# Groups of 3, 6, 6, 7 chunks in the feed-forward networks of an encoder step, with block splits respread and one weight split on GpSimd

### What is the reference?

```python
D_MODEL, D_FF, SEQ, DEC_BATCH, DEC_SEQ = 1024, 2816, 512, 8, 16

def swiglu(h, w_gate, w_up, w_down):
    return (jax.nn.silu(h @ w_gate) * (h @ w_up)) @ w_down

for layer in range(2):
    x = x + 0.5 * swiglu(rms_norm(x, norm_g[layer, 0]), ...)
    x = x + mixer(rms_norm(x, norm_g[layer, 1]))   # attention + convolution, then pooling
    x = x + 0.5 * swiglu(rms_norm(x, norm_g[layer, 2]), ...)
return rms_norm(x, final_norm_g)
```

### What was edited?

The groups become 3, 6, 6, 7. One chunk per network goes from the plain products to the steps (27 steps instead of 26); the first group's output units have three chunks to add up and the last group's seven. The seventh chunk's hidden values lie in the space of the weight sums, which are read by then. The splits of x's blocks come in another order: B11, B21 and T1 stand between the output units, T2, B22, T3 and T4 in the first step of a network. The low part of the last of a step's seven weight blocks is made by GpSimd (`last_low`, two subtractions, between the sums for the next step) instead of VectorE.

```diff
-GROUPS = (4, 6, 6, 6)
+GROUPS = (3, 6, 6, 7)
 PLAIN = GROUPS[0]
 FAST = FT - PLAIN
 SLOTS = 6
+PLAIN_UNITS = [(0, 0), (1, 0), (0, 1), (1, 1), (2, 0), (2, 1)]
+LAST_K = GROUPS[3]
...
-    return 4 * s + SPLIT_PART[slot]
+    return 3 * s + SPLIT_PART[slot]
...
+        last_hi = over("last_hi", [P, TOKENS], arena + 30720, F32R)
+        last_lo = over("last_lo", [P, TOKENS], arena + 33280, F32R)
...
-        BLOCKS = ["T3", "T2", "B11", "B21", "T1", "T4", "B22"]
+        BLOCKS = ["B11", "B21", "T1", "T2", "B22", "T3", "T4"]
...
-                pe.wait_ge(fast_split, split_at(s, slot))
+                if SPLIT_PART[slot] == 4:
+                    pe.wait_ge(last_split, s + 1)
+                else:
+                    pe.wait_ge(fast_split, split_at(s, slot))
...
             def blocks_between(index, phase, i, q):
 
                 if (i, q) == (0, 3):
-                    act.wait_ge(in_mm, IN_UNIT[phase] + 8)
+                    act.wait_ge(in_mm, IN_UNIT[phase] + 2 * PLAIN)
                     block_split("B11")
+                elif (i, q) == (1, 1):
                     block_split("B21")
-                elif (i, q) == (1, 1):
+                elif (i, q) == (1, 3):
+                    act.wait_ge(block_made, 8 * index + MADE["T1"])
                     block_split("T1")
-                elif (i, q) == (1, 3):
-                    act.wait_ge(block_lo, 7 * index + BLOCKS.index("T1") + 1)
-                    block_split("T4")
                 elif (i, q) == (2, 1):
-                    block_split("B22")
+                    fast_high(N_STEPS * index, 1)
                 elif (i, q) == (2, 3):
-                    fast_high(N_STEPS * index, 1)
                     fast_high(N_STEPS * index, 2)
-                elif (i, q) == (3, 1):
-                    fast_high(N_STEPS * index, 3)
-                elif (i, q) == (3, 3):
-                    fast_high(N_STEPS * index, 4)
...
                 if behind:
                     gate_high(fast - 1)
+                if s % N_STEPS == 0:
+                    act.wait_ge(block_made, 8 * index + MADE["T2"])
+                    block_split("T2")
+                    fast_high(s, 3)
                 copy(s, fast, 0)
+                if s % N_STEPS == 0:
+                    block_split("B22")
+                    fast_high(s, 4)
                 if s % N_STEPS:
                     fast_high(s, 3)
...
                 gate_low(fast)
                 if more and not last:
                     fast_high(s + 1, 2)
+                if s % N_STEPS == 0:
+                    block_split("T3")
+                    act.wait_ge(block_made, 8 * index + MADE["T4"])
+                    act.wait_ge(block_lo, 7 * index + BLOCKS.index("T1") + 1)
+                    block_split("T4")
                 if behind:
...
             def fast_low(s, part):
 
+                if part == 4:
+                    return
                 dve.wait_ge(fast_hi, 4 * s + part)
                 dve.tensor_tensor(split_target(in_lo, s, part), split_source(s, part), split_target(in_hi, s, part).bitcast(F32),
                                   ALU.subtract).then_inc(fast_split, 1)
...
+                if s % N_STEPS == 0:
+                    dve.wait_ge(block_made, 8 * index + MADE["T4"])
+                    block_split(index, "T2")
+                    fast_low(s, 3)
+                    block_split(index, "B22")
+                    fast_low(s, 4)
                 if behind:
                     gate_high(s - 1, fast - 1)
                     up_high(s - 1, fast - 1, g, i - 1)
...
                 if more and not last:
                     fast_low(s + 1, 2)
+                if s % N_STEPS == 0:
+                    block_split(index, "T3")
+                    block_split(index, "T4")
                 if behind:
                     lower_split(index, g, i - 1)
...
                 def blocks_between(i, q):
                     if (i, q) == (0, 3):
                         block_split(index, "B11")
+                    elif (i, q) == (1, 1):
                         block_split(index, "B21")
-                    elif (i, q) == (1, 1):
+                    elif (i, q) == (1, 3):
                         block_split(index, "T1")
-                    elif (i, q) == (1, 3):
-                        block_split(index, "T4")
                     elif (i, q) == (2, 1):
-                        block_split(index, "B22")
+                        fast_low(N_STEPS * index, 1)
                     elif (i, q) == (2, 3):
-                        fast_low(N_STEPS * index, 1)
                         fast_low(N_STEPS * index, 2)
-                    elif (i, q) == (3, 1):
-                        fast_low(N_STEPS * index, 3)
-                    elif (i, q) == (3, 3):
-                        fast_low(N_STEPS * index, 4)
 
                 for g, gk in enumerate(GROUPS):
                     f0 = sum(GROUPS[:g])
                     for i in range(gk) if g else ():
...
+            def last_low(s):
+
+                pool.wait_ge(fast_hi, 4 * s + 4)
+                for part in (slice(0, width_of(s) // 2), slice(width_of(s) // 2, width_of(s))):
+                    last = pool.tensor_tensor(split_target(in_lo, s, 4)[:, 0, part], split_source(s, 4)[:, 0, part],
+                                              split_target(in_hi, s, 4)[:, 0, part].bitcast(F32), ALU.subtract)
+                last.then_inc(last_split, 1)
+
...
                     weight_sum(raw[2], raw[2], raw[3], ALU.add, width)
+                    if i:
+                        last_low(s - 1)
                     if i == 0:
                         pool.wait_ge(block_lo, 7 * index + BLOCKS.index("B21") + 1)
                     if s:
-                        pool.wait_ge(fast_split, 4 * (s - 1) + 3)
+                        pool.wait_ge(fast_split, 3 * (s - 1) + 3)
                     pool.wait_ge(sum_done, 4 * s + 1)
                     weight_sum(sums[:, 0], raw[2], raw[0], ALU.subtract, width)
                     pool.wait_ge(sum_done, 4 * s + 2)
                     weight_sum(sums[:, 1], raw[3], sums[:, 0], ALU.subtract, width)
                     if s:
-                        pool.wait_ge(fast_split, 4 * (s - 1) + 4)
+                        pool.wait_ge(last_split, s)
                     weight_sum(sums[:, 2], raw[1], sums[:, 0], ALU.subtract, width)
+                last_low(N_STEPS * (index + 1) - 1)
 
             pool.memset(ident[:], 0.0).then_inc(ident_cleared, 1)
             pool.wait_ge(ident_cleared, 1)
```

More of the change, by code:

```diff
@@ L27 @@
 SEVEN = (1, 2)
-assert sum(GROUPS) == FT and max(GROUPS) == SLOTS
+assert sum(GROUPS) == FT and len(PLAIN_UNITS) == 2 * PLAIN
 CHUNK, WINDOW, HD = 64, 128, 64
@@ L130, in split_at, with ends @@
 def split_at(s, slot):
-    return 4 * s + SPLIT_PART[slot]
+    return 3 * s + SPLIT_PART[slot]
 def weight_slot(s, slot):
     return 7 if slot == 5 and s % N_STEPS % 2 else slot
+def ends(fast):
+    return fast % FAST in (5, 11, 18)
 def read_at(fast, which):
-    order = ("low gate", "high up", "high gate") if fast % 6 == 5 else ("low gate", "high gate", "high up")
+    order = ("low gate", "high up", "high gate") if ends(fast) else ("low gate", "high gate", "high up")
     return 3 * fast + order.index(which) + 1
 def copy_at(fast, slot):
-    return 3 * fast + ((0, 2, 4) if fast % 6 == 5 else (0, 4, 2)).index(slot) + 1
+    return 3 * fast + ((0, 2, 4) if ends(fast) else (0, 4, 2)).index(slot) + 1
 def hidden_at(index, g, i, half):
@@ L310, in build @@
         f_out_lo = over("f_out_lo", [P, 2, SLOTS, P], OUT_LO, F32R)
+        last_hi = over("last_hi", [P, TOKENS], arena + 30720, F32R)
+        last_lo = over("last_lo", [P, TOKENS], arena + 33280, F32R)
+        last_out_hi = over("last_out_hi", [P, 2, LAST_K, P], OUT_HI, F32R)
+        last_out_lo = over("last_out_lo", [P, 2, LAST_K, P], OUT_LO, F32R)
         t2a = over("t2a", [P, HALF], OUT_HI + 6144)
@@ L431, in build @@
         values_mm, attn_hi, attn_lo = sem("values_mm"), sem("attn_hi"), sem("attn_lo")
+        last_split = sem("last_split")
         sum_done, fast_hi, fast_split = sem("sum_done"), sem("fast_hi"), sem("fast_split")
@@ L454, in in_bank, with out_bank @@
         def in_bank(phase, u):
-            return 2 * (u % 3) if phase == "ffn0" else 2 * (u % 2)
+            return (0, 2, 4, 0, 2, 0)[u] if phase == "ffn0" else 2 * (u % 2)
         def out_banks(g, i):
             return 2 if (g, i) == (3, 3) else 4
+        def out_bank(g, i, q):
+            return 4 + (q + (g == 3)) % out_banks(g, i)
         def rows_pair(r, i):
@@ L520, in in_free @@
                 s = N_STEPS * FFN_INDEX[phase] + f - PLAIN
-                eng.wait_ge(fast_split, 4 * s + 2)
+                eng.wait_ge(fast_split, 3 * s + 2)
                 eng.wait_ge(sum_done, 4 * s + 4 - tile)
@@ L559, in hidden_block, with hidden_part, out_parts @@
             return f_hi[:, f, cols(half)], f_lo[:, f, cols(half)]
+        def hidden_part(tensor, last, i, half):
```

(133 more changed lines are left out.)

11 lines of the change are left out of this document (6 added, 5 removed).

### What does the profiler show before the change?

How to read it: one execution, slowest core, us unless ns; L and a number is a source line. 1 busy time by engine, 2 the same in 40 slices (tenths; PEclk the granted TensorE clock), 3 DMA queues, 4 the chain that set the end, 5 groups by cost and what they waited for, 6 DMA issues and landing times. The chain is left out here.

```text
span 1986.4 us, 35197 instructions
## 1 busy us (share of the span) xinstructions
PE 1978.6 (100%) x13462; PEld 1957.5 (99%) x13462; DVE 1418.2 (71%) x2263; ACT 932.5 (47%) x1642; POOL 964.0 (49%) x1043
## 2 busy tenths in 40 slices
PE   9999999999999999999999999999999999999998
PEld 8999999999999999999999999999999999999998
DVE  5778687664766667878766668778767866878665
ACT  6354454543434435445455345454545535455443
POOL 2556666632000055676663336666743355666643
PEclk9999999999999999999999999999999999999999
DMA  6232324323222223232432222323332223232412
GB/s 162 74 86 70 101 70 117 101 58 95 66 64 65 56 73 86 77 95 69 117 102 75 64 65 75 96 80 91 102 109 70 67 57 86 77 99 65 122 38 86
DMA packets 312853, 165.28 MB, mean 83 GB/s; under 512 B 15539, under 2 KB 310271, under 8 KB 312688
## 3 DMA queue, kind: packets, MB, share of 16 engines
q1 hardware_dynamic: 307840, 157.31, 28.4%
q0 software_dynamic: 2672, 4.65, 1.0%
q10 hardware_dynamic: 2176, 1.07, 0.2%
HBM read 159.01 MB, written 4.00 MB: 82 GB/s over the span
## 5 line engine op out<-in xcount | busy, mean ns | idle before, releaser
L2401 POOL TENSOR_TENSOR sums<-in_raw,sums 128x256 f32<-128x256 f32 (+1 forms) x416 | 440.1, 1088 | 12.1 <-DVE in_lo L1751 3.9
L2401 POOL TENSOR_TENSOR sums<-in_raw 128x256 f32<-128x256 f32 (+1 forms) x208 | 179.9, 885 | 429.7 <-DVE in_lo L1751 377.4
L895 PE MATMUL psum<-xg_hi,in_lo 128*128 128x320 f32 x1152 | 356.0, 309 | 0.0
L893 PE MATMUL psum<-xg_hi,in_hi 128*128 128x320 f32 x1152 | 355.9, 309 | 0.0
L894 PE MATMUL psum<-xg_lo,in_hi 128*128 128x320 f32 x1152 | 355.9, 309 | 0.0
L1751 DVE TENSOR_TENSOR in_lo<-in_raw,in_hi 128x1024 fp32r<-128x1024 f32 (+1 forms) x208 | 271.9, 1309 | 42.5 <-ACT in_hi L1306 42.2
L893 PE MATMUL psum<-mix_hi,in_hi 128*128 128x320 f32 x864 | 267.0, 309 | 0.0
L894 PE MATMUL psum<-mix_lo,in_hi 128*128 128x320 f32 x864 | 267.0, 309 | 0.0
L895 PE MATMUL psum<-mix_hi,in_lo 128*128 128x320 f32 x864 | 267.0, 309 | 0.0
L1306 ACT ACTIVATE in_hi<-in_raw 128x1024 fp32r<-128x1024 f32 (+1 forms) x208 | 205.0, 991 | 111.7 <-PE psum L895 111.7
L744 PE MATMUL psum<-xg_hi,in_hi 128*128 128x320 f32 x800 | 252.3, 315 | 0.9 <-DVE in_lo L1792 0.6
(11 more groups left out here) (267 smaller groups left out, 4560.9 us busy)
## 6 DMA issues: line engine op xcount, KB each, us to landing
in_raw<-in_ffn_w_gate SPq DMA_DIRECT2D x87, 512.0 KB, 5.2
in_raw<-in_ffn_w_up SPq DMA_DIRECT2D x86, 512.0 KB, 4.0
in_raw<-in_ffn_w_down SPq DMA_DIRECT2D x64, 384.0 KB, 4.0
out_raw<-in_ffn_w_down SPq DMA_DIRECT2D x32, 384.0 KB, 3.5
out_raw<-in_ffn_w_down SPq DMA_DIRECT2D x32, 256.0 KB, 2.9
in_raw<-in_mix_w_in SPq DMA_DIRECT2D x14, 512.0 KB, 4.6
out<-y_nat SPq DMA_DIRECT2D x5, 512.0 KB, 3.1
in_raw<-in_mix_w_in SPq DMA_DIRECT2D x8, 256.0 KB, 4.5
```

Of the source, the lines that this page charges most:

```text
L893: pe.matmul(dst, w_hi[:, k], v_hi, start=k == 0 and slot in (0, 1, 4), stop=False, skip_group_check=True)
L895: end = pe.matmul(dst, w_lo[:, k], v_hi, start=False, stop=k == wide - 1, skip_group_check=True)
L2401: last = pool.tensor_tensor(to[:, part], a[:, part], b[:, part], op)
```

### How long did it take before?

| | |
|---|---|
| time, median of 3 (lowest to highest) | 1988.15 us (1987.78 to 1989.62) |
| the profiled execution's own time | 1988.24 us |
| its span | 1986.4 us |
| TensorE busy, matmuls | 1978.6 us (100%), 13462 |
| VectorE busy | 1418.2 us (71%) |
| ScalarE busy | 932.5 us (47%) |
| GpSimd busy | 964.0 us (49%) |
| mean granted TensorE clock | 0.999 |

### Faster or slower?

Change in run time: +0.44%.

The kernel after takes 1997.31 us (median of 5, 1996.3 to 1998.24) against 1988.15 (median of 5): ratio 1.0044, 95% interval 1.003 to 1.0058. It is 9.2 us slower, with 48 matmuls fewer.

What follows compares the result with a forecast made beforehand. TensorE was taken to set the end, with work in every stretch. From 1988.15 us, 7.0 us came off for fewer matmuls and 11.2 us of waiting over four networks was added: 1992.3 us, range 1981.0 to 1999.0.

Steps and rivals of the forecast that it cites:

- both places of waiting: First group's output units, 1.9 us per network, and first steps, about 0.9 us more; four networks lose 11.2 us.
- The gain: On TensorE's path, net 48 matmuls fewer at 0.146 us each, worth 7.0 us if TensorE stays fed.
- The wait between the output units: First group: VectorE needs about 3.5 us per pair against 2.64, so TensorE waits an estimated 1.9 us per network.
- The wait in the first steps: T3 and T4 stand on VectorE ahead of the evacuation that frees a bank: about 0.9 us more per network.
- GpSimd's extra low part: In the other steps GpSimd's extra split was said to have time and VectorE to gain; no size given.

### Why was the prediction right, and what it mis-sized?

The change makes the kernel slower because TensorE, which had work in every stretch, now waits 16.2 us more, while its 48 fewer matmuls are worth 7.0 us: 9.2 us, from 1988.15 to 1997.31. The prediction, 1992.3 us with a range of 1981.0 to 1999.0, had the direction and both places of waiting. It forecast 4.2 us of the 9.2; that the time lies inside the range owes much to the range's width, 18 us.

**The gain.** I took 48 matmuls at 0.146 us, 7.0 us in all. Right: after the change TensorE issues 370 matmuls in 54 us of plain units, the same 0.146 us each, and with most of the waits taken out (the low parts of three of x's blocks and GpSimd's low part cut to 8 columns, two splits reordered) the kernel took 1982.43 us, 5.5 below the kernel before, run beside it.

**The wait between the output units.** I said that a pair of output units of the first group, shortened from 3.5 to 2.64 us, gives VectorE, with about 3.5 us of work for two updates, a weight split and a block split, too little time, and put 1.9 us on each network. I did not work the 1.9 out of the 3.5; three pairs that are each 0.9 us short would have made 2.6. The mechanism held where GpSimd is at work: the pair with T1's split takes VectorE 3.67 us from start to start, and TensorE's gaps in these units grew from 0.5 to 10.0 us. With the groups put back to 4, 6, 6, 6 and the rest kept they were gone. The size was 7.6 us in my sum and 9.4 in the trace: about 2.2 us in networks 2 to 4, and 3.3 in the first. But the pair with B21's split, with GpSimd mostly idle, takes only 2.67 us, so that VectorE then nearly keeps up; the rows lay the shortfall on what GpSimd adds, which no run isolates. And one wait of 0.8 us in each of networks 2 to 4 has no block split in it: it stayed when the low parts of the three blocks were cut to 8 columns, and stands behind a weight split of 1.15 us beside the last of GpSimd's differences of x's blocks. I had named these differences, sixteen a network, as reaching into the stretch, which they do (the row that I gave shows only eight of them).

**The wait in the first steps.** This is the term that I mis-sized: 0.9 us per network, measured 2.0, 8.2 us in all instead of 3.6. I had counted the low parts of T3 and T4 as one delay of the evacuation behind them. They make two waits, and I left out the larger. TensorE needs T3 itself 1.3 us before VectorE has made it, since on VectorE and on ScalarE two weight splits of the next step stand ahead of it; and then it waits another 0.5 us for the bank, since T4's low part stands ahead of the high gate's evacuation. With T3 moved ahead of one weight split on both engines, and T4 behind the evacuation on VectorE, the kernel took 1992.3 us, 5.0 less.

**GpSimd's extra low part.** I said that the other steps have time for it. As the kernel stands the runs agree: cut to 8 columns it gave back 1.6 us of 9.2, inside intervals that overlap, and with VectorE making it again the kernel took 1996.62 us against 1997.31, a difference inside the spread of the runs. But the second step has little time to spare: with T3 and T4 moved, TensorE waited 2.5 us in all for GpSimd's low part there.

**What I left out.** The last group's output units, with seven chunks instead of six, lose less than before (0.4 us of gaps against 2.0).

**The main cause, by part.** The new order, with GpSimd's low part and the groups as before, cost 7.8 us: 1995.69, with 8.0 us of gaps in the first steps and none in the first group's output units. The new groups add 1.6 on top: 10.0 us of waiting between these output units, 7.0 less for the matmuls, 1.7 less in the last group, which makes 1.3; the rest is below what the runs resolve.

**What would not have helped.** Splitting B11 and B21 in the last plain unit, where VectorE had been idle for 4.4 us, gave 1995.14 us instead of the 1988 to 1990 that I expected. Networks 2 to 4 have 2.2 us less of gaps. In the traced execution the first network has 1.9 more, because the last plain unit's hidden values come late behind the two splits and 3 us of matmuls then run at the lower of TensorE's two clocks (0.267 us apart instead of 0.146). In the second network the two splits and GpSimd's differences of the blocks ran side by side, and four of the differences took 6.48 us instead of 3.96.

### What carries over to other kernels?

Where one engine has work without a break, fewer instructions for it shorten the stretch in which its helpers must do theirs; add up the helper's work for each pair of units against the new length before counting the gain. In an engine's fixed order, ask of every piece that is moved not only when its own result is needed, but what stands behind it, such as an evacuation that frees a bank. Before filling an idle stretch of one engine, look at what the others do in it: here VectorE's splits and GpSimd's subtractions lengthened each other. And time a helper's work as it runs beside the others: VectorE's work for a pair of units took 2.67 us alone and 3.67 beside GpSimd.

### What did the hardware show?

- A low split of 128 x 384 on VectorE took 0.54 to 0.56 us with GpSimd idle. Of the 23 in the kernel after that overlapped a GpSimd instruction by more than 0.1 us, 12 took 0.98 to 1.28 us, 4 about 0.69, and 7 no longer than alone. It goes the other way too: four of GpSimd's subtractions of 128 x 320 took 6.48 us beside two block splits, 3.96 without them. Updates with an operand in PSUM kept their 0.47 to 0.49 us.
- In one execution TensorE's granted clock fell to its lower level (matmuls 0.267 us apart instead of 0.146) for 3.2 us, soon after TensorE had waited 2.3 us.
- Cut from 256 columns to 8, GpSimd's subtraction fell only from 1.02 us (0.74 at 192 columns) to 0.57 on the mean, with 0.20 us the least and 1.2 the most. What fills the rest was not separated. The row is of the run with the low part of the seventh block cut alone:

```profile
L2438 POOL TENSOR_TENSOR in_lo<-sums,in_hi 128x8 fp32r<-128x8 f32 x108 | 61.1, 566 | 358.1 <-ACT in_hi L1335 358.1
```
